# A 31-tap depthwise convolution as one padded row, with eight of its taps moved from VectorE to ScalarE and GpSimd

**Profile.** How to read it: one execution, slowest core, us unless ns; L and a number is a source line. 1 busy time by engine, 2 the same in 40 slices (tenths; PEclk the granted TensorE clock), 3 DMA queues, 4 the chain that set the end, 5 groups by cost and what they waited for, 6 DMA issues and landing times. The chain is left out here.

```text
span 4296.3 us, 46176 instructions
## 1 busy us (share of the span) xinstructions
PE 3770.0 (88%) x18394; PEld 2966.6 (69%) x18394; DVE 2056.0 (48%) x3135; ACT 870.4 (20%) x1683; POOL 1417.2 (33%) x622
## 2 busy tenths in 40 slices
PE   6897888999989679976999899969999888889998
PEld 2673457888878468845878566757878566667877
DVE  3696553123456346645223467844122377753122
ACT  2212412110021233311100244421000344501000
POOL 3220024226653100004446322225445322244444
PEclk9997879999999889988999899989999899989999
DMA  4442412212123000011322121113322221123322
GB/s 157 129 146 79 162 40 59 64 50 69 59 59 84 15 13 1 1 59 59 103 88 94 58 81 45 45 50 88 98 85 83 63 68 50 30 77 90 98 85 73
DMA packets 400355, 306.83 MB, mean 71 GB/s; under 512 B 11228, under 2 KB 367782, under 8 KB 399559
## 3 DMA queue, kind: packets, MB, share of 16 engines
q1 hardware_dynamic: 397464, 302.52, 23.3%
q10 hardware_dynamic: 2671, 1.30, 0.1%
HBM read 297.48 MB, written 6.29 MB: 71 GB/s over the span
## 5 line engine op out<-in xcount | busy, mean ns | idle before, releaser
L396 POOL TENSOR_TENSOR low<-raw,high 128x1024 fp32r<-128x1024 f32 (+1 forms) x437 | 1058.9, 2424 | 1397.7 <-DVE high L328 1397.7
L456 PE MATMUL scores<-high 128*128 128x512 f32 (+1 forms) x2496 | 964.8, 387 | 144.2 <-POOL low L396 136.8
L456 PE MATMUL scores<-low,high 128*128 128x512 f32 (+1 forms) x2496 | 950.4, 381 | 0.0
L456 PE MATMUL scores<-high,low 128*128 128x512 f32 (+1 forms) x2496 | 948.4, 380 | 0.0
L328 DVE CAST high<-raw 128x1024 fp32r<-128x1024 f32 (+1 forms) x437 | 408.8, 936 | 710.9 <-PE scores L456 396.9
L456 PEld LDWEIGHTS scores<-high 128*128 128x128 f32 x2496 | 483.1, 194 | 251.1 <-POOL low L396 146.2
L456 PE MATMUL bank<-high 128*128 128x512 f32 (+1 forms) x1760 | 648.4, 368 | 0.0
L456 PE MATMUL bank<-low,high 128*128 128x512 f32 (+1 forms) x1760 | 648.1, 368 | 0.0
L456 PE MATMUL bank<-high,low 128*128 128x512 f32 (+1 forms) x1760 | 647.3, 368 | 0.0
L456 PEld LDWEIGHTS scores<-high,low 128*128 128x128 f32 x2496 | 481.5, 193 | 90.6
L456 PEld LDWEIGHTS scores<-low,high 128*128 128x128 f32 x2496 | 483.5, 194 | 86.3 <-issue 0.5
(11 more groups left out here) (553 smaller groups left out, 4376.8 us busy)
## 6 DMA issues: line engine op xcount, KB each, us to landing
raw<-in_mlp_w SPq DMA_DIRECT2D x128, 512.0 KB, 4.1
raw<-in_w_in SPq DMA_DIRECT2D x76, 512.0 KB, 3.9
ring<-in_ada_w SPq DMA_DIRECT2D x32, 1024.0 KB, 7.3
raw<-in_w_gate SPq DMA_DIRECT2D x44, 512.0 KB, 3.9
raw<-in_w_up SPq DMA_DIRECT2D x44, 512.0 KB, 3.9
raw<-in_w_down SPq DMA_DIRECT2D x40, 512.0 KB, 3.5
mix<-in_ada_w SPq DMA_DIRECT2D x16, 1024.0 KB, 6.5
raw<-in_od_w_in SPq DMA_DIRECT2D x29, 512.0 KB, 3.9
```

The lines of the kernel that those rows point to most:

```text
L396: pool.tensor_tensor(tile(low, u), tile(raw, u), tile(high, u).bitcast(F32), ALU.subtract)\
L456: mm = pe.matmul(out(p), stationary, moving, start=(k0 + k == 0 and i == 0), stop=(k0 + k == job.kc - 1 and i == len(pairs) - 1))
```

**Starting point.**

- time, median of 3 (lowest to highest): 4295.98 us (4293.09 to 4296.55)
- profiled execution: own time, span: 4298.1 us, 4296.3 us
- busy over the whole span: PE, DVE, ACT, POOL: 88%, 48%, 20%, 33%
- taps on VectorE (L786): first and last start: 174.5 us, 350.2 us
- ScalarE's copies of V (L1719): first and last start, each: 341.44 us, 349.22 us, 0.60 us
- first matmul of the layer norm (L1518) starts: 351.55 us

**Reference program.**

```python
def depthwise_conv(x, w, b=None):
    width = w.shape[0]                       # 31
    left = (width - 1) // 2
    y = lax.conv_general_dilated(x, w[:, None, :].astype(x.dtype), (1,), [(left, width - 1 - left)],
                                 dimension_numbers=('NWC', 'WIO', 'NWC'), feature_group_count=x.shape[-1])
    return y if b is None else y + b

def conformer_conv(p_glu, conv_w, conv_b, ln_g, ln_b):
    a, gate = jnp.split(p_glu, 2, axis=-1)
    u = depthwise_conv(a * jax.nn.sigmoid(gate), conv_w, conv_b)
    return jax.nn.silu(layer_norm(u, ln_g, ln_b))
```

**Modification.** The latent and the context columns of a chunk lie in one row, `pad`, with 30 zero columns (`GAP`) between them, so that a tap is one operation on `TG` = 798 columns. VectorE does the first 23 taps of a chunk, alternately into two accumulators, then adds the two and adds the sum of the other eight: 25 steps a chunk, 100 in all, 6 a unit. Of the last eight taps, ScalarE multiplies a shifted row by its weight into one of two product buffers, and GpSimd adds the products up (a copy, then seven additions, per chunk), two taps a unit in units 2 to 17. Sum and products lie in the space of V, so ScalarE's copies of V wait for the whole convolution. The layer norm works on 798 columns and writes SiLU in two parts.

```diff
+GAP = 2 * (CW // 2)
+TG = T + GAP + TC
...
 def layer_norm_silu(nc, m, u, dst, g, b):
...
-        segs = (LAT, CTX)
+        segs = ((0, T), (T + GAP, TC))
+
+        @block.gpsimd
+        def _(pool):
+            for t in (mean, rstd):
+                pool.memset(t[:, T:T + GAP], 0.0).then_inc(cleared, 1)
...
-                act.activation(dst[:, c, :], u[:, c, :], ACT.Silu, scale=g[:, c:c + 1], bias=b[:, c:c + 1])\
-                    .then_inc(done, 1)
+                for (t0, tn), (d0, _) in zip(segs, (LAT, CTX)):
+                    act.activation(dst[:, c, d0:d0 + tn], u[:, c, t0:t0 + tn], ACT.Silu, scale=g[:, c:c + 1],
+                                   bias=b[:, c:c + 1]).then_inc(done, 1)
+
+class LateTaps(Side):
...
+    N, PER_UNIT = 8, 2
...
+    def scalar(self, act, u):
+        for c, i in self.at(u):
+            n, tap = self.N * c + i, CW - self.N + i
+            if n == 0:
+                act.wait_ge(self.free, 32)
+            if i == 0:
+                self.stored(act, 2 * c + 1, 0, 1)
+            if n >= 2:
+                act.wait_ge(self.added, n - 1)
+            act.activation(self.product[:, n % 2, :], self.pad[:, c, tap:tap + TG], ACT.Copy,
+                           scale=self.w[:, c, tap:tap + 1]).then_inc(self.weighed, 1)
+
+    def gpsimd(self, pool, u):
+        for c, i in self.at(u):
+            n = self.N * c + i
+            pool.wait_ge(self.weighed, n + 1)
+            if i == 0:
+                if c:
+                    pool.wait_ge(self.convolved, self.steps * c)
+                pool.tensor_copy(self.total[:, :], self.product[:, n % 2, :]).then_inc(self.added, 1)
+            else:
+                pool.wait_ge(self.added, n)
+                pool.tensor_tensor(self.total[:, :], self.total[:, :], self.product[:, n % 2, :], ALU.add)\
+                    .then_inc(self.added, 1)
...
-                with buffers(nc, conv=[P, 4, TA]) as conv:
-                    with buffers(nc, pad_lat=[P, 4, T + CW - 1], pad_ctx=[P, 4, TC + CW - 1], flat=[P, 2, 512],
-                                 **pair) as (pad_lat, pad_ctx, flat, *halves):
+                with buffers(nc, conv=[P, 4, TG]) as conv:
+                    with buffers(nc, pad=[P, 4, TG + GAP], odd_taps=[P, TG], flat=[P, 2, 512],
+                                 **pair) as (pad, odd_taps, flat, *halves):
+                        spare = v[:, :, :].rearrange("p b n -> p (b n)")
+                        late_taps = spare[:, 0:TG]
+                        product = spare[:, TG:3 * TG].rearrange("p (i n) -> p i n", i=2)
...
-                        steps = [(c, n) for c in range(4) for n in range(2 * CW)]
+                        n_own = CW - LateTaps.N
+                        steps = [(c, n) for c in range(4) for n in range(n_own + 2)]
                         last_unit, per_unit = 18, -(-len(steps) // 17)
...
                             for c, n in steps[(u - 2) * per_unit:(u - 1) * per_unit] if 2 <= u <= last_unit else []:
+                                base, acc = (n_own + 2) * c, (conv[:, c, :], odd_taps[:, :])
+                                at = min(n, n_own - 1)
+                                src, w = pad[:, c, at:at + TG], small.conv_w[:, c, at:at + 1]
...
-                                tap(dve, signals[0], [(conv[:, c, t0:t0 + tn], pad[:, c, :], small.conv_w[:, c, :],
-                                                       small.conv_b[:, c:c + 1])
-                                                      for (t0, tn), pad in ((LAT, pad_lat), (CTX, pad_ctx))],
-                                    n, 2 * CW * c)
...
+                                elif n < n_own:
+                                    dve.wait_ge(convolved, base + n - 1)
+                                    ins = dve.scalar_tensor_tensor(out=acc[n % 2], in0=src, scalar=w, in1=acc[n % 2],
+                                                                   op0=ALU.mult, op1=ALU.add)
+                                elif n == n_own:
+                                    dve.wait_ge(convolved, base + n)
+                                    ins = dve.tensor_tensor(acc[0], acc[0], acc[1], ALU.add)
+                                else:
+                                    dve.wait_ge(convolved, base + n)
+                                    dve.wait_ge(late.added, LateTaps.N * (c + 1))
+                                    ins = dve.tensor_tensor(acc[0], acc[0], late_taps[:, :], ALU.add)
...
+                        def values(act, c, b, y):
+                            if b == 0:
+                                act.wait_ge(late.convolved, len(steps))
+                            return act.activation(v[:, b, :], y, ACT.Copy)
```

More of the change, by code:

```diff
@@ L1508, in layer_norm_silu @@
     n = 4 * P
-    with buffers(nc, sq=[P, 4, TA], mean=[P, TA], rstd=[P, TA]) as (sq, mean, rstd), \
-            stage(nc, "summed", "meant", "centred", "squared", "squares_summed", "rooted", "scaled", "done", "chain") as \
-            (block, summed, meant, centred, squared, squares_summed, rooted, scaled, done, chain):
-        segs = (LAT, CTX)
+    with buffers(nc, sq=[P, 4, TG], mean=[P, TG], rstd=[P, TG]) as (sq, mean, rstd), \
+            stage(nc, "cleared", "summed", "meant", "centred", "squared", "squares_summed", "rooted", "scaled", "done",
+                  "chain") as \
+            (block, cleared, summed, meant, centred, squared, squares_summed, rooted, scaled, done, chain):
+        segs = ((0, T), (T + GAP, TC))
[3 more added lines that the diff above has]
+                pool.memset(t[:, T:T + GAP], 0.0).then_inc(cleared, 1)
         @block.tensor
@@ L1534, in _ @@
             dve.wait_ge(meant, 2)
+            dve.wait_ge(cleared, 2)
             for c in range(4):
@@ L1555, in _, with __init__, with_signals, at @@
                 act.wait_ge(scaled, c + 1)
-                act.activation(dst[:, c, :], u[:, c, :], ACT.Silu, scale=g[:, c:c + 1], bias=b[:, c:c + 1])\
-                    .then_inc(done, 1)
+                for (t0, tn), (d0, _) in zip(segs, (LAT, CTX)):
[3 more added lines that the diff above has]
+    N, PER_UNIT = 8, 2
+    SIGNALS = ("late_weighed", "late_added")
+    def __init__(self, free, pad, w, total, product, steps, starts):
+        self.free = free
+        self.pad, self.w, self.total, self.product, self.steps, self.starts = pad, w, total, product, steps, starts
+    def with_signals(self, signals):
+        self.weighed, self.added = signals
+    def at(self, u):
+        return [(c, self.PER_UNIT * (u - u0) + i) for c, u0 in enumerate(self.starts) for i in range(self.PER_UNIT)
+                if 0 <= u - u0 < self.N // self.PER_UNIT]
+    def scalar(self, act, u):
[21 more added lines that the diff above has]
+                    .then_inc(self.added, 1)
 def residual(x, gate):
@@ L1670, in even_mixer @@
             with ExitStack():
-                with buffers(nc, conv=[P, 4, TA]) as conv:
-                    with buffers(nc, pad_lat=[P, 4, T + CW - 1], pad_ctx=[P, 4, TC + CW - 1], flat=[P, 2, 512],
-                                 **pair) as (pad_lat, pad_ctx, flat, *halves):
+                with buffers(nc, conv=[P, 4, TG]) as conv:
[4 more added lines that the diff above has]
+                        product = spare[:, TG:3 * TG].rearrange("p (i n) -> p i n", i=2)
                         before = Norm(m, x, mix, conv[:, 3, :], DC, toks, D, scale, shift(0), halves=halves)
                         half = CW // 2
-                        clear_tiles(nc, [pad_lat[:, :, 0:half], pad_lat[:, :, half + T:], pad_ctx[:, :, 0:half],
-                                         pad_ctx[:, :, half + TC:]])
-                        data = [pad_lat[:, :, half:half + T], pad_ctx[:, :, half:half + TC]]
+                        clear_tiles(nc, [pad[:, :, 0:half], pad[:, :, half + T:half + T + GAP], pad[:, :, half + TG:]])
+                        data = [pad[:, :, half:half + T], pad[:, :, half + T + GAP:half + TG]]
                         def value(c):
@@ L1697, in qk @@
                             return act.activation((q, k)[c // 4][:, c % 4, t0:t0 + tn], y, ACT.Copy)
-                        steps = [(c, n) for c in range(4) for n in range(2 * CW)]
+                        n_own = CW - LateTaps.N
+                        steps = [(c, n) for c in range(4) for n in range(n_own + 2)]
                         last_unit, per_unit = 18, -(-len(steps) // 17)
+                        late = LateTaps(written, pad, small.conv_w, late_taps, product, n_own + 2,
+                                        [2 + (n_own + 2) * c // per_unit for c in range(4)])
@@ L1704, in convolve @@
                         def convolve(dve, u, stored, signals):
+                            convolved, = signals
                             for c, n in steps[(u - 2) * per_unit:(u - 1) * per_unit] if 2 <= u <= last_unit else []:
+                                base, acc = (n_own + 2) * c, (conv[:, c, :], odd_taps[:, :])
```

(26 more changed lines are left out.)

**Predicted.** VectorE was taken to set the end of the first layer's projection stage. Net 11 us there, 3.6 us for V's copies, near 1 us for layer norm, less 2 us idle: 14 us slower, 4310 us, 4292 to 4321 in 8 of 10.

**Effect.** The edit hardly moved the run time (+0.29%).

| | before | after |
|---|---|---|
| time, median of 9 (lowest to highest) | 4296.37 us (4291.58 to 4302.58) | 4309.31 us (4305.97 to 4315.19) |
| profiled execution: own time, span | 4298.1 us, 4296.3 us | 4312.82 us, 4311.0 us |
| last convolution step on VectorE ends | 350.67 us | 359.66 us |
| first matmul of the layer norm starts | 351.55 us | 363.60 us |

The ratio is 1.0029, with a 95% interval of 1.0020 to 1.0038: the kernel is 0.3% slower, by 13 us. The forecast was 4310 us.

What follows compares the result with a forecast made beforehand.

Steps and rivals of the forecast that it cites:

- VectorE's own work falls by 36 us: In the first layer's convolution stage: 124 tap pairs at 1.06 us, 131 us, become 100 operations of about 0.95 us, 95 us.
- GpSimd gives back 45 us in additions and 2 us in copies: Same stage: 28 GpSimd additions stop VectorE about 1.6 us each, 45 us; four copies perhaps 2 us; net stage growth 11 us.
- VectorE's early idle time gives 2 us back: Early in the convolution stage, VectorE's idle time was to absorb 2 us of the added time.
- The copies of V add 3.6 us: After the convolution: six copies of V out of PSUM, 0.60 us each, now wait for all of it, adding 3.6 us.
- The wider layer norm costs near 1 us: Layer norm after the stage: 30 columns wider and four more activations, together near 1 us.
- The way to the other side: GpSimd's additions do not hold VectorE up; its stage shrinks to TensorE's, saving about 7 us: 4289 us; no separate chance given.

**Why the prediction was right.**

The main cause: each GpSimd addition on 798 columns holds VectorE up for about 1.5 us, and VectorE's program is what ends the convolution's stage. Moving a tap to GpSimd thus takes 0.96 us from VectorE and costs it 1.5 us of standing still. With the additions cut to 32 columns and all else kept, the kernel took 4288.09 us; with all taps back on VectorE, in the same padded row, 4287.01 us; the changed kernel 4309.31 us and the kernel before 4294 to 4296 us.

The forecast was 4310 us out of a sum of +14 us, and the slowdown is 12.9 us. Its terms follow; where a time is compared, it is counted from a weight rounding of VectorE that starts at 159.85 us before and 160.57 us after and precedes the first tap.

- *VectorE's own work falls by 36 us.* Right. Taps on 798 columns start 0.96 us apart, where 0.95 us was worked out from taps on 256 and 512 columns; 84 of them, eight one-input steps of 0.60 us and eight additions of about 1.0 us are 94 us, against 130 us before.
- *GpSimd gives back 45 us in additions and 2 us in copies.* Right in kind, 5 us too large. The stretched time inside VectorE's steps is 74 us after: 64.1 us in the 84 taps and 9.8 us in the other 16 steps. Before it was 32 us (120 taps at 0.83 us for 0.74 us, 120 at 0.63 us for 0.47 us, and some 2 us in the eight first taps), so 42 us are new. The share of an addition that VectorE loses was taken from the subtraction (2.1 of 2.53 us); of the two additions behind a subtraction the first costs 1.34 us and the second 1.65 us.
- *VectorE's early idle time gives 2 us back.* Wrong in sign. In front of its products of values and gates, which precede the first taps, VectorE idles 12.8 us after and 10.2 us before: it has less to do in its first unit and TensorE comes no earlier. The three terms make between 8 and 9 us, and the last convolution step ends 8.3 us later than before.
- *The copies of V add 3.6 us.* Right as a wait: 3.9 us lie between VectorE's last step and the layer norm's first matmul, and 0.9 us before, so 3.1 us are new. That the time falls when this wait goes is not shown. With the last chunk's scratch kept out of V, so that V was free a chunk earlier, the layer norm started 0.9 us behind VectorE, and the kernel took 4308.58 us. There VectorE's last step came 0.9 us later, as the last chunk's additions held it longer, and the layer norm took 1.2 us more, so that the trace gained 1 us, less than the times can tell.
- *The wider layer norm costs near 1 us.* Mis-sized: 4.1 us from its first matmul to VectorE's first step of the rotation behind it. Of these, 2.3 us are its first 16 matmuls, which run at a lower granted clock behind 4.93 us in which TensorE did nothing; in the kernel with all taps on VectorE they take the 5.40 us of before. From VectorE's mean on, the wide norm takes 32.8 us where the narrow one took 30.9 us; in the four other kernels measured it took 31.8 to 33.1 us, so its width and its four activations cost 0.8 to 2.2 us.

Busy time and clock over those 16 matmuls, of the kernel before, and of the changed kernel (third number from the end is the granted clock, as a share of full speed):

```profile
350.70:357.00 6.30, 5.40 (x16) 2.96 (x16) 0.75 (x3) 0.00 (x0) 0.00 (x0) 1.00 0.01 3
```

```profile
359.70:371.30 11.60, 7.66 (x16) 3.82 (x16) 0.73 (x3) 3.04 (x6) 0.18 (x2) 0.71 0.01 1
```

Full speed is 2.4 GHz; 0.71 is a stretch that is partly at 1.2 GHz. With V free a chunk earlier the share was 0.63 behind 3.63 us of idle time, and with all taps on VectorE 1.00 behind 1.00 us. With short additions or short taps the 16 matmuls took 5.40 us as well, behind 1.02 us. So the larger part of this term goes with the time for which TensorE waits at the stage's end; no run changed that idle time alone.

Together 8.3, 3.1 and 4.1 us make 15.4 us in the traces, where the two profiled executions differ by 14.7 us and the medians by 12.9 us. The terms that were too large and the ones too small nearly cancel, so the closeness of the sum is luck; its sign is not. The way to the other side, 4289 us if the additions did not hold VectorE up, is what the short additions gave: 4288.09 us. No more than about 7 us could be had, as the forecast said: TensorE is then busy for 19.1 to 20 us of the 20 us from 320 us on, and the three kernels that relieve VectorE in three ways took 4287.01, 4288.09 and 4287.40 us.

The rival causes fall. ScalarE's weighings and the new waits are whole in the kernel with short additions, and cost nothing that shows there; in the changed kernel VectorE idles 0.1 us in front of each kind of closing addition. GpSimd being too slow is ruled out by the kernel with VectorE's taps cut to 32 columns: 4287.40 us with every GpSimd instruction whole, and a full TensorE.

**What to carry to other kernels.**

Beside a full VectorE, GpSimd was no second lane here. Price a move by what GpSimd's instruction takes from VectorE, read from a stretched VectorE instruction (here 1.5 us), not by GpSimd's idle time, and compare it with what the operation costs on VectorE (here 0.96 us). The Trainium skill, page "GPSIMD Engine Reference", section "3.1 Elementwise — side-by-side cycle accounting", gives a two-input addition on 2048 columns as 1.96 times as long on GpSimd as on VectorE; the traces come near, 1.85 us against 0.99 us on 798 columns. As about 1.5 us of each GpSimd addition were VectorE's loss, the move cost more than the tap that it saved. Fewer, longer VectorE instructions were the gain hidden in this change: two segments in one padded row with zeros between them, 128 steps for 248, took 7.5 us off by themselves and brought the stage close to TensorE's pace.

**What the runs showed of the hardware that was not expected.**

One-input steps of VectorE are held up as well: an accumulator's first tap, a multiplication by a weight with one tensor input, takes 0.69 us where it runs alone and 2.77 us beside GpSimd's subtraction. The holding is mutual, 0.48 us an addition for GpSimd. A GpSimd copy holds less than an addition: beside a copy of 1.20 us such a VectorE step took 1.22 us, 0.53 us more than alone. How long an addition holds VectorE depended on which rows it worked on: with sum and products in the padded input instead of V, the tap beside the first of two additions took 2.69 or 2.70 us instead of 2.38 us; why was not tested. And idle time of TensorE in front of a short stage was followed by slower matmuls in it: the layer norm's 16 took 5.40 us behind 1.0 or 1.6 us of idle time, and 7.66 and 8.45 us behind 4.9 and 3.6 us. From the kernel after, the two one-input steps beside a subtraction and a copy:

```profile
222.71 2.77 DVE L1773 TENSOR_SCALAR conv<-pad,params 128x798 f32<-128x798 f32 x1
225.40 1.22 DVE L1777 TENSOR_SCALAR odd_taps<-pad,params 128x798 f32<-128x798 f32 x1
```

```profile
221.97 3.08 POOL L398 TENSOR_TENSOR low<-raw,high 128x1024 fp32r<-128x1024 f32 x1 [4.55 <-DVE high L330]
224.99 1.20 POOL L1607 COPY qkv<-qkv 128x798 f32<-128x798 f32 x1
```
